# Grouped-query attention: inverse softmax sums spread by TensorE over the outputs, and copies of the differential steps on VectorE

## What was changed

GQA steps no longer multiply their exponentials by the inverse sums: VectorE only takes both reciprocals, and the transposes wait for the exponentials alone. The outputs are left unnormalised until the four GQA steps of a query tile are through. Then, in the step for context queries, a chunk of eight matmuls is added: each has a column of the inverse sums, repeated 64 times, as its stationary operand and the identity as its moving one, so that four heads' pairs of inverse sums lie in one bank in the layout of the outputs. VectorE multiplies the four outputs by that bank. The last chunk of each differential step, one transposed block with the output of the GQA step before it, is copied by VectorE, where ScalarE did it.

```diff
--- before.py
+++ after.py
@@ -1194,7 +1194,7 @@
     kind_of = [kind for kind, _, _ in steps]
     e_blocks = {"gqa": 10, "diff": 5, "ctx gqa": 4, "ctx diff": 2}
     o_blocks = {"gqa": 1, "diff": 1, "ctx gqa": 2, "ctx diff": 2}
-    parts_of = {"gqa": 2, "diff": 1, "ctx gqa": 1, "ctx diff": 1}
+    parts_of = {"gqa": 0, "diff": 1, "ctx gqa": 1, "ctx diff": 1}
     mods = [(L, 16 + j) for j in range(4)] + ([(L + 1, j) for j in range(8)] if more else [])
     mod_at = {1 + (2 if more else 3) * (j - 2): j for j in range(2, len(mods))}
     turn_at = {2: 0} | {s + 1: j // 2 for s, j in mod_at.items() if j % 2 == 1}
@@ -1202,9 +1202,9 @@
 
     chunks, of_step = [], []
 
-    def add_chunk(first, n, o, mod, by, turn=None):
+    def add_chunk(first, n, o, mod, by, turn=None, inv=None):
         c = len(chunks)
-        chunks.append((first, n, o, mod, by, sum(x[4] == by for x in chunks) + 1, turn))
+        chunks.append((first, n, o, mod, by, sum(x[4] == by for x in chunks) + 1, turn, inv))
         of_step[-1].append(c)
 
     of_step.append([])
@@ -1218,7 +1218,9 @@
         while n - first > 4 or (n - first == 4 and o is not None):
             add_chunk(first, 4, None, None, "act")
             first += 4
-        add_chunk(first, n - first, o, None, "act" if kind == "diff" and s and kind_of[s - 1] == "gqa" else "dve")
+        add_chunk(first, n - first, o, None, "dve")
+        if kind in ("ctx gqa", "ctx diff"):
+            add_chunk(0, 0, None, None, "dve", inv=s // 9)
         if s in mod_at:
             add_chunk(0, 0, None, mod_at[s], "act")
         if s in turn_at:
@@ -1354,18 +1356,27 @@
                     scores(2)
                 s = i - 1
                 for c in of_step[s] if i else ():
-                    first, n, o, mod, _, _, turn = chunks[c]
+                    first, n, o, mod, _, _, turn, inv = chunks[c]
                     if c >= 2:
                         pe.wait_ge(*freed(c - 2))
                     if n:
-                        parts = parts_of[kind_of[s]]
-                        pe.wait_ge(m.sem("e_ready"), e_count[s] + min(parts, (first + n + 4) // 5))
+                        if kind_of[s] == "gqa":
+                            pe.wait_ge(m.sem("exp_done"), 2 * s + (first + n + 4) // 5)
+                        else:
+                            pe.wait_ge(m.sem("e_ready"), e_count[s] + 1)
                         for j in range(n):
                             b = first + j
                             last = nc.tensor.transpose(bank(c)[:, j * P:(j + 1) * P], m.e[:, s % 3, b * P:(b + 1) * P],
                                                        m.cst[:, K_ID:K_ID + P])
                     if o is not None:
                         last = values(o, bank(c)[:, n * P:])
+                    if inv is not None:
+                        pe.wait_ge(m.sem("sums_inverted"), 4 * inv + 4)
+                        for j in range(4):
+                            for half in range(2):
+                                last = nc.tensor.matmul(bank(c)[half * HD:(half + 1) * HD, j * P:(j + 1) * P],
+                                                        m.a_st[:, 9 * inv + 2 * j, 4 + half:5 + half].broadcast_to([P, HD]),
+                                                        m.cst[:, K_ID:K_ID + P], start=True, stop=True)
                     if turn is not None:
                         pe.wait_ge(*freed(mod_chunk[2 * turn + 1]))
                         for t in range(4):
@@ -1405,7 +1416,7 @@
                 ins.then_inc(m.sem("exp_done"), 1)
 
             def copy(s, c):
-                first, n, o, mod, by, _, _ = chunks[c]
+                first, n, o, mod, by = chunks[c][:5]
                 if mod is not None:
                     act.wait_ge(m.sem("slab_used"), mod + 1)
                     if mod >= 8:
@@ -1414,12 +1425,8 @@
                                          bank(c)[:, 0:W256], ACT.Copy).then_inc(m.sem("chunk_copied_act"), 1)
                 elif by == "act":
                     act.wait_ge(m.sem("chunk_done"), done_of(c))
-                    ins = nc.scalar.activation(m.eT[:, s % 2, first:first + n, :].rearrange("p t c -> p (t c)"),
-                                               bank(c)[:, 0:n * P], ACT.Copy)
-                    if o is not None:
-                        _, qt, j = steps[o]
-                        ins = nc.scalar.activation(m.rq[:, j, POS[qt], :], bank(c)[:, n * P:(n + 1) * P], ACT.Copy)
-                    ins.then_inc(m.sem("chunk_copied_act"), 1)
+                    nc.scalar.activation(m.eT[:, s % 2, first:first + n, :].rearrange("p t c -> p (t c)"),
+                                         bank(c)[:, 0:n * P], ACT.Copy).then_inc(m.sem("chunk_copied_act"), 1)
 
             def square(s):
                 kind, qt, j = steps[s]
@@ -1469,16 +1476,10 @@
                 kind = kind_of[s]
                 a = m.a_st[:, s, :]
                 e = m.e[:, s % 3, :]
+                dve.wait_ge(m.sem("exp_done"), 2 * s + 2)
                 if kind == "gqa":
-                    for half in range(2):
-                        dve.wait_ge(m.sem("exp_done"), 2 * s + half + 1)
-                        done = order.step(nc.vector.reciprocal(a[:, 4 + half:5 + half], a[:, 2 + half:3 + half]))
-                        dve.wait_ge(*done)
-                        eh = e[:, half * T:(half + 1) * T]
-                        nc.vector.tensor_scalar(eh, eh, a[:, 4 + half:5 + half], None, ALU.mult
-                                                ).then_inc(m.sem("e_ready"), 1)
-                    return done
-                dve.wait_ge(m.sem("exp_done"), 2 * s + 2)
+                    nc.vector.reciprocal(a[:, 4:6], a[:, 2:4]).then_inc(m.sem("sums_inverted"), 1)
+                    return
                 if kind == "diff":
                     done = order.step(nc.vector.reciprocal(a[:, 4:6], a[:, 2:4]))
                     dve.wait_ge(*done)
@@ -1532,9 +1533,13 @@
                     maximum(i + 2)
                 s = i - 1
                 for c in of_step[s] if i else ():
-                    first, n, o, mod, by, _, turn = chunks[c]
+                    first, n, o, mod, by, _, turn, inv = chunks[c]
                     if by == "dve":
                         dve.wait_ge(m.sem("chunk_done"), done_of(c))
+                        if inv is not None:
+                            dve.wait_ge(*freed(o_chunk[9 * inv + 6]))
+                            o4 = m.rq[:, 0:4, POS[inv], :]
+                            ins = nc.vector.tensor_tensor(o4, o4, bank(c).rearrange("p (j c) -> p j c", j=4), ALU.mult)
                         if turn is not None:
                             layer, slab = mods[2 * turn]
                             ins = add_mod_bias(nc, m, layer, 6 + c % 2, 2 * slab, 4)
```

## The computation

```python
GQA_HEADS, GQA_KV_HEADS, HEAD_DIM, DIFF_HEADS = 8, 2, 64, 4     # Q_BLOCK = 128, float32

def gqa_block(q, k, v):
    s = jnp.einsum('bqkgd,bskd->bkgqs', q, k).astype(jnp.float32) * (HEAD_DIM ** -0.5)
    p = jax.nn.softmax(s, axis=-1).astype(v.dtype)
    return jnp.einsum('bkgqs,bskd->bqkgd', p, v)

def diff_block(q, k, v, lam):
    s = jnp.einsum('bqhmd,bshmd->bhmqs', q, k).astype(jnp.float32) * (HEAD_DIM ** -0.5)
    p = jax.nn.softmax(s, axis=-1)
    p = p[:, :, 0] - lam * p[:, :, 1]
    return jnp.einsum('bhqs,bshe->bqhe', p.astype(v.dtype), v)
```

## Baseline

| | before |
|---|---|
| median of three runs | 2397.18 us (2396.67 to 2400.28) |
| span of the profiled execution | 2394.2 us |
| TensorE matmul (PE) busy | 2328.6 us, 97% |
| VectorE (DVE) busy | 1493.5 us, 62% |
| ScalarE (ACT) busy | 1077.1 us, 45% |
| first and last weighing of a GQA step (L1478) | 323.7 and 1625.0 us |

### Profiler output for the unedited kernel

The page is one execution under the profiler, slowest core; times in us unless marked ns, Lnnn a source line. Parts: engine busy times, 40 slices in busy tenths (PEclk is TensorE's granted clock), DMA queues, the critical chain, the costliest instruction groups (busy, mean ns, idle before and its releaser), DMA issues. The chain is left out here.

```text
span 2394.2 us, 40924 instructions
## 1 busy us (share of the span) xinstructions
PE 2328.6 (97%) x16479; PEld 2154.5 (90%) x16479; DVE 1493.5 (62%) x2403; ACT 1077.1 (45%) x2141; POOL 193.2 (8%) x161
## 2 busy tenths in 40 slices
PE   7999999899999999999999999999999999999999
PEld 6877877799999999999998787778999999999998
DVE  5335567686664865856653564787676668467473
ACT  5533356644442642533345343674444345344252
POOL 1430000100003000000125200010000120000000
PEclk8999999999999999999999999999999999999999
DMA  9324252032235122331341152202222422323222
GB/s 282 111 68 154 90 168 80 22 100 65 72 114 159 54 89 71 89 106 54 91 139 53 51 188 94 68 1 71 80 80 80 157 81 71 106 59 102 66 72 84
DMA packets 246698, 224.03 MB, mean 94 GB/s; under 512 B 6976, under 2 KB 232336, under 8 KB 246000
## 3 DMA queue, kind: packets, MB, share of 16 engines
q1 hardware_dynamic: 242528, 219.25, 29.4%
q0 software_dynamic: 512, 0.66, 0.3%
q10 hardware_dynamic: 3472, 1.52, 0.2%
HBM read 211.70 MB, written 9.70 MB: 92 GB/s over the span
## 5 line engine op out<-in xcount | busy, mean ns | idle before, releaser
L2352 ACT ACTIVATE ring_high<-raw 128x512 fp32r<-128x512 f32 (+1 forms) x278 | 158.2, 609 | 253.0 <-PE ps L2708 146.2
L2496 DVE TENSOR_TENSOR ring_low<-raw,ring_high 128x512 fp32r<-128x512 f32 (+1 forms) x278 | 204.4, 760 | 74.9 <-ACT ring_high L2352 70.7
L2778 PE MATMUL ps<-hH,ring_low 128*128 128x320 f32 x640 | 198.0, 309 | 0.3
L2778 PE MATMUL ps<-hH,ring_high 128*128 128x320 f32 x640 | 197.8, 309 | 0.0
L2778 PE MATMUL ps<-hL,ring_high 128*128 128x320 f32 x640 | 197.8, 309 | 0.0
L359 PE MATMUL ps<-wH,hL 128*128 128x512 f32 (+1 forms) x460 | 177.6, 386 | 5.1 <-DVE wL L874 2.6
L1561 DVE SCALAR_TENSOR_TENSOR xT<-ps,mod,xT 128x512 f32<-128x512 f32 (+1 forms) x128 | 64.0, 545 | 189.4 <-PE ps L2708 189.4
L359 PE MATMUL ps<-wH,hH 128*128 128x512 f32 (+1 forms) x460 | 171.0, 372 | 0.0
L2708 PE MATMUL ps<-gH,ring_low 128*128 128x320 f32 x704 | 160.9, 310 | 0.3 <-DVE xT L1561 0.3
L2708 PE MATMUL ps<-gH,ring_high 128*128 128x320 f32 x704 | 160.4, 309 | 0.0
L2708 PE MATMUL ps<-gL,ring_high 128*128 128x320 f32 x704 | 160.4, 309 | 0.0
(11 more groups left out here) (384 smaller groups left out, 6233.0 us busy)
## 6 DMA issues: line engine op xcount, KB each, us to landing
raw<-in_w_in SPq DMA_DIRECT2D x56, 1024.0 KB, 5.4
raw<-in_w_ffn_in SPq DMA_DIRECT2D x88, 512.0 KB, 5.2
gmod<-in_w_mod SPq DMA_DIRECT2D x16, 1024.0 KB, 5.7
modw<-in_w_mod SPq DMA_DIRECT2D x16, 1024.0 KB, 6.0
raw<-in_w_ffn_out SPq DMA_DIRECT2D x16, 1024.0 KB, 5.5
b_raw<-in_w_branch SPq DMA_DIRECT2D x22, 512.0 KB, 4.2
head_w<-in_w_mod SPq DMA_DIRECT2D x8, 1024.0 KB, 12.6
raw<-in_w_out SPq DMA_DIRECT2D x8, 1024.0 KB, 6.3
```

The costliest lines, as they stand in the source:

```text
L2352: nc.scalar.activation(ring_block(m.ring_high, b, src.shape[1], src.shape[2]), src, ACT.Copy).then_inc(m.sem("w_high"), 1)
L2496: nc.vector.tensor_tensor(ring_block(m.ring_low, b, nk, cols), src, ring_block(m.ring_high, b, nk, cols).bitcast(F32), ALU.subtract).then_ ...
L2778: last = nc.tensor.matmul(m.ps[:, plan.banks[n, 0][BANK[what]], 0:HALF], w[:, k, :], a[:, k, :], start=(first and k == 0 and q == 0), stop ...
```

## A guess before measuring

The prediction took TensorE to bound the attention stages. It added 4.2 us of spreading matmuls and took off 7 us of waits, -3 us in sum, so 2394 us, with a range of 2385 to 2402 us.

## Timing with the edit

About level: a run takes 0.28% more time than it did.

The changed kernel takes 2406.7 us (median of seven runs, 2403.73 to 2410.23), the kernel before in the runs beside it 2398.91 us. The ratio is 1.0028 (95% interval 1.0017 to 1.0038): slower by about 6.7 us, and by 4.1 us at the low end of the interval.

The account below looks back on a forecast made before the run.

Parts of the forecast that it names:

- TensorE sets the pace: In the attention stages TensorE is busy all 40 us of both stretches, so only its own ended waits count.
- The added term, 4.2 us: Eight spreading chunks on TensorE, one per query tile and layer, eight matmuls each at about 0.52 us, 4.2 us in all.
- The saving of 7 us: Transposes' waits for chunk copies, 9.7 us at weight load and 6.1 us at matmul, both layers: about half goes.
- ScalarE's waits for values: ScalarE loses the wait for GQA values before the moved copies, which held up its next exponentials and copies.
- the multiplication by the spread sums is hidden: VectorE's 512-column multiplication, about 0.69 us, eight times, is hidden by the following score product except at stage ends.
- The way to the other side: Copies queue on VectorE behind a row maximum; TensorE waits 0.3 us in 32 pairs: about 2404 us; slower's chance 0.16.

## Looking back

### Why the prediction was wrong

The main cause of the outcome is the work that the change put between TensorE's own. The eight chunks of matmuls that spread the inverse sums, one for each query tile and layer, cost 7.0 us on its path through the two attention stages (281.61 us from the first score product to the last value product with them, 274.58 us without). All else that the change does gave back 2.7 us, so the path grew by 4.4 us. With the chunks left out the kernel ran at 0.9985 of the time before (0.9974 to 0.9997), with them at 1.0028 (1.0017 to 1.0038). The prediction was 2394 us, from 4.2 us added and 7 us saved; the measured time was 2406.7 us.

**That TensorE sets the pace** held, more strictly than the prediction used it. Before the first chunk, and from there to the second and to the third, the score products keep the same distances to 0.02 us in both kernels, with VectorE relieved of 6.1 us in 88 us of layer 1 (72.72 us busy before, 66.61 after). A stage in which one engine is always busy returns nothing for relief of the others, except where that engine does wait.

**The added term, 4.2 us, is the step that failed first.** It priced a chunk's eight matmuls at 0.52 us, from a row of twenty instructions in 1.31 us that it took for twenty matmuls. In the code that row is ten matmuls (five key blocks, two heads); each of these float32 matmuls stands as two instructions in the trace. The trace of before had the count: that line has 640 instructions, and the 32 GQA steps of both layers have ten matmuls each, 320 in all. Eight matmuls are 16 instructions. With the spreading matmuls made twice, eight more cost 0.87 us in a chunk, not 0.52. The prediction also put what surrounds the matmuls at nothing:

- In the first two chunks of each layer the transition to a chunk of its own adds 0.2 to 0.3 us, 1.0 to 1.2 us in all, 4.6 us for the four.
- Behind the third chunk of each layer TensorE waits 1.16 us until VectorE, busy with a row maximum, has copied a differential output out of the bank that comes next. With twice the matmuls it waits 0.29 us and goes on after the same time. So the turn of the banks sets this price and not the matmuls; such a chunk costs 1.13 us, 2.3 us for the two.
- The fourth chunk falls into the stage's last step, where TensorE had waited 0.9 us for a copy of VectorE, and costs about 0.1 us (10.57 us from the last score product to the last value product with it, 10.48 without).

That is how 7.0 us comes about, and not eight times 1.17.

The Trainium skill says, in FP8 and Floating Point Precision, TensorE Precision Notes, that true FP32 takes four passes through the array. The trace agrees roughly for stationary operands of 128 columns: five products by 128 columns took 1542.39 - 1541.17 = 1.22 us, 0.244 us each, where an estimate from that page, four times 128 columns at 2.4 GHz, gives 0.213 us. In TensorEngine Tiling, When to Use Tiling, the Trainium skill names 2x column tiling for a stationary operand of 64 columns. The trace agrees with that factor: ten such products took 1.25 us (1538.06 to 1539.31 in the kernel before), about as long as five of the wider ones.

**The saving of 7 us is the second step that failed.** The prediction set the waits for chunk copies at the weight load, 9.7 us, beside those at the matmul, 6.1 us, and expected about half to go, 7 us; that is nearly half of their sum and more than all of the second. These are two views of the same waits: each of the twelve at the matmul ends together with one at the weight load, so only the smaller sum was there to be won. It expected that the rest would end on copies that stay where they are. In the trace all twelve end on such copies, ScalarE's of four blocks, and none on a copy that moved. And the waits lay almost all at the starts and ends of the stages. Of the kernel before's 9.7 us, the middle of the two stages (330 to 430 us and 1515 to 1603 us) has 0.5. The changed kernel's rows for the same copies, us and times:

```profile
  PEld ps L1369: 5.6, 13
  PE ps L1369: 2.9, 7
```

They are 3.2 us fewer at the matmul with the chunks and 2.2 us fewer without (3.9 us left); without the chunks the path was 2.7 us shorter than before. Of that the move of the copies alone won 1.4 us (275.84 against 277.24 us), and the weights left unnormalised the rest, by difference. That ScalarE's waits for values went away, as forecast, was true and worth little: with the copies moved alone TensorE's waits for ScalarE's remaining copies fell from 6.1 to 4.1 us, at the stages' ends, and in the middle TensorE did not wait for them.

**That the multiplication by the spread sums is hidden** held: VectorE took 0.69 us for it, and TensorE's next score product covered it.

**The way to the other side**, that the moved copies queue on VectorE behind a row maximum and TensorE waits 0.3 us for them in each pair of steps, named a time near the measured one, 2404 us, by a mechanism that did not happen; that it came near is chance. With the copies put back on ScalarE the kernel took 1.0027 of the time before (1.0018 to 1.0036), as slow as the changed kernel, and with the copies moved alone 0.9995 (0.9985 to 1.0005). VectorE was then busy 77 of 88 us, and TensorE kept step with the kernel before. TensorE did wait for VectorE behind a row maximum at the third chunk of each layer, but for a copy that was VectorE's before the change too.

The profiled executions differ by 10.6 us, more than the 4.4 us of the path. Of the rest 1.8 us had come before the first score product, where the kernels are alike, 3.4 us between the first merge and the second attention stage, where the clock differed (below), and 1.0 us at the other changes of stage. No run here ties these parts to the change: the first score product began between 319.3 and 324.2 us in the six kernels' profiles, though the code ahead of it is the same, and the clock differs between runs of one kernel too.

### What to carry to other kernels

Where an engine is busy through a whole stage, price a change by the instructions that it adds to that engine, and take that count from the code and the trace together: a matmul of the code can be two instructions of the trace, so a row's time is divided by matmuls, not by its count. Work that is put in between also takes its turn in shared buffers; look at who must empty the next one, for a wait there can set the price in place of the work. Relief of the other engines is worth only the waits of the full one, counted once, and at the place where they occur. Before matmuls take over the spreading of a small factor from an engine that has time to spare, weigh them against the waits that truly end.

### What the runs showed of the hardware

The times of one kernel spread with the granted clock of TensorE by more than the change moved them. Of the 28 runs of the kernel before, the ten with a mean granted clock of 0.994 took 2396.0 to 2398.1 us, and the twelve with 0.990 or 0.991 took 2402.1 to 2404.6 us. The trace shows where: TensorE falls to the lower of its two levels, 1.2 GHz, for a while at a change of stage, where it stands partly idle (24.99 us busy of 30 in the first stretch), and how long differs between the profiles. In the profiled execution of before, two stretches behind the end of layer 0:

```profile
1200.00:1230.00 30.00, 24.99 (x166) 24.65 (x165) 18.63 (x29) 13.87 (x23) 8.62 (x5) 0.89 0.23 71
1230.00:1260.00 30.00, 30.00 (x200) 29.30 (x199) 9.99 (x15) 13.47 (x23) 1.41 (x2) 1.00 0.49 177
```

and in that of the changed kernel:

```profile
1200.00:1230.00 30.00, 25.46 (x167) 24.99 (x165) 16.44 (x24) 7.34 (x12) 13.87 (x8) 0.87 0.34 106
1230.00:1260.00 30.00, 29.54 (x184) 29.57 (x185) 16.00 (x24) 17.56 (x30) 1.41 (x2) 0.90 0.36 128
```

The column after POOL is the granted clock as a share of full speed: 0.89 and 1.00 before, 0.87 and 0.90 after, in work that the change does not touch. By an estimate from these shares that is about 7 us at the lower level before and 14 us after. Over all runs the mean clock was 0.9923 for the kernel before, 0.9917 for the changed one and 0.9926 with the spreading left out, which does not set the kernels apart. At like clock they stand apart as the path does: at 0.993 the five runs of the kernel before took 2399.1 to 2401.7 us and the three of the changed one 2403.7 to 2406.6 us, means 4.2 us apart, where the path grew by 4.4 us. A difference of a quarter of a per cent in a kernel of this length therefore needs several runs, a comparison at like clock, or one of the starts on the busy engine inside the stage, which repeated to 0.02 us.
